# A norm's multiplies moved to GpSimd, input sums moved ahead of the MLP, and the last tokens ended by halves

### What is the reference?

```python
D_MODEL = 2048; BATCH = 8; SEQ = 2048; D_FF = 4 * D_MODEL

def rmsnorm(x, g):
    xf = x.astype(jnp.float32)
    y = xf * lax.rsqrt(jnp.mean(xf * xf, axis=-1, keepdims=True) + NORM_EPS)
    return (y * g.astype(jnp.float32)).astype(x.dtype)
...
        mix = jnp.concatenate([fox.reshape(B, S, FOX_W), swa.reshape(B, S, SWA_Q_W)], axis=-1) @ w_out[l]
        x = x + gt_a * rmsnorm(mix, g_post_mix[l])

        # ---- channel mixing: squared-ReLU MLP ----
        h = rmsnorm(x, g_pre_mlp[l]) * (1.0 + sc_m) + sh_m
        y = jnp.square(jax.nn.relu(h @ w_up[l])) @ w_down[l]
        x = x + gt_m * rmsnorm(y, g_post_mlp[l])
```

### What does the change do?

- The second norm of token tile 2 (its `p2`): the 16 products with the root go from VectorE to GpSimd, without the feature scale `Av`; ScalarE, which shifted by a bias and wrote `h2`, now also scales by `Av`. The root is written to `accs[1]` in SBUF instead of a PSUM bank, since GpSimd reads it.
- The sums for the first MLP unit on VectorE: before, A, two weight sums and half of B stood behind blocks 9 and 10 of the last tile's out projection, and the rest (half of B, C, D, E and three weight sums) behind it. Now A, all five weight sums, B and C stand behind blocks 9 to 15, four at a time, the rest in the last; D and E stand behind it.
- The end of the first token half: 18 blocks at three a unit and then two a unit, where there were 16 (the fifth unit with four) and then two; the buffers for the residual are two from block 8 on, where they were eight until block 16. One wait of ScalarE is for block 7 instead of 15.
- The end of the last tokens: the total of the second tile's squares is made before that of the first, and ScalarE makes its root before it squares the last block of the first tile. The 32 blocks run over all features of the second tile and then of the first, instead of tile by tile within a feature block. Each is loaded and stored singly instead of in pairs.

The diff, cut to its core:

```diff
--- before.py
+++ after.py
@@ -667,7 +667,8 @@
     def sbank(s):
         return bank[(5, 6, 7)[s % 3]]
 
-    FC = list(range(64))
+
+    POOL_HALF = (5,)
 
 
@@ -1144,7 +1145,7 @@
             act.wait_ge(*at("total", s))
             act.activation(out=b[:, :], in_=b[:, :], func=AF.Ln, bias=EPS, scale=1.0 / D).then_inc(*up("ln2", s))
             act.wait_ge(*at("ln2", s))
-            act.activation(out=b[:, :], in_=b[:, :], func=AF.Exp, scale=-0.5).then_inc(*up("root", s))
+            act.activation(out=(accs[1] if s in POOL_HALF else b)[:, :], in_=b[:, :], func=AF.Exp, scale=-0.5).then_inc(*up("root", s))
 
         def norm_group(t, m):
             for what, i in GROUP[m]:
@@ -1160,11 +1161,12 @@
                         act.wait_ge(*at("mixw", 7, 3))
                     square(Y[t % 2][:, i, :], accs[1], i == 0, (t, 1, i))
                 else:
-                    act.wait_ge(*at("y2", t, i))
+                    pooled = 2 * t + 1 in POOL_HALF
+                    act.wait_ge(*(at("pool_mul", t, i) if pooled else at("y2", t, i)))
                     if t == 2 and i == 0:
                         act.wait_ge(*at("out", 2 * KC + 3))
                     act.activation(out=h2w[:, i, :] if t == 2 else mix[:, i, tok(t)], in_=Y[t % 2][:, i, :], func=AF.Identity,
-                                   bias=col(modT, 48 + i)).then_inc(*up("h2", t, i))
+                                   bias=col(modT, 48 + i), scale=Av[:, 2, i:i + 1] if pooled else 1.0).then_inc(*up("h2", t, i))
 
         for t in range(1, NT):
             for m in range(KC):
@@ -1379,7 +1381,7 @@
                     ins.then_inc(*(up("tmp", t, i)))
                     dve.wait_ge(*(at("tmp", t, i)))
                     dve.tensor_tensor(out=y[:, i, :], in0=bank[4][:, :], in1=x[:, i, :], op=ALU.add).then_inc(*up("x1", t, i))
-                elif what == "p2":
+                elif what == "p2" and 2 * t + 1 not in POOL_HALF:
                     if i == 0:
                         dve.wait_ge(*at("root", 2 * t + 1))
                     if i % 4 == 0:
@@ -1387,6 +1389,11 @@
                     ins = dve.scalar_tensor_tensor(out=y[:, i, :], in0=y[:, i, :], scalar=Av[:, 2, i:i + 1], in1=sbank(2 * t + 1)[:, :],
                                                    op0=ALU.mult, op1=ALU.mult)
                     ins.then_inc(*up("y2", t, i))
+
+        early = [lambda p=p: sum_in(dve, 0, "A", p) for p in range(8)]
+        for i in (3, 4, 1, 6, 7):
+            early.append(lambda i=i: weight_sum(dve, 0, i))
+        early += [lambda w=w, p=p: sum_in(dve, 0, w, p) for w in "BC" for p in range(8)]
 
         for t in range(1, NT):
             for m in range(KC):
@@ -1397,14 +1404,9 @@
                     dve.wait_ge(*at("x1", t - 1, mm))
                     dve.tensor_scalar(out=Y[t % 2][:, mm, :], in0=bank[i % 4][:, :], scalar1=col(wob, mm), scalar2=None,
                                       op0=ALU.add).then_inc(*up("out_y", i))
-                if t == NT - 1 and m == 9:
-                    for p in range(8):
-                        sum_in(dve, 0, "A", p)
-                if t == NT - 1 and m == 10:
-                    weight_sum(dve, 0, 3)
-                    weight_sum(dve, 0, 4)
-                    for p in range(4):
-                        sum_in(dve, 0, "B", p)
+                if t == NT - 1 and m >= 9:
+                    for f in early[4 * (m - 9):4 * (m - 8) if m < KC - 1 else None]:
+                        f()
 
         mlp_vector(dve)
 
@@ -1476,6 +1478,13 @@
             for what, i in GROUP[m]:
                 if what == "p1" and i:
                     add(accs[1], (t, 1, i))
+                if what == "p2" and 2 * t + 1 in POOL_HALF:
+                    if i == 0:
+                        pool.wait_ge(*at("root", 2 * t + 1))
+                    if i % 4 == 0:
+                        pool.wait_ge(*at(f"x1s{i // 4}", t))
+                    b = Y[t % 2][:, i, :]
+                    pool.tensor_tensor(out=b, in0=b, in1=accs[1][:, :], op=ALU.mult).then_inc(*up("pool_mul", t, i))
 
         for t in range(1, NT):
             for m in range(KC):
@@ -1637,45 +1646,46 @@
 
     def finished(n):
 
-        if 65 <= n < 70:
-            return range(3 * (n - 65), 3 * (n - 64) + (n == 69))
-        return range(16 + 2 * (n - 70), 18 + 2 * (n - 70)) if 70 <= n < 78 else ()
+        if 65 <= n < 71:
+            return range(3 * (n - 65), 3 * (n - 64))
+        return range(18 + 2 * (n - 71), 20 + 2 * (n - 71)) if 71 <= n < 78 else ()
 
     def last_group(n):
         return UNITS[n][0] == "D" and UNITS[n][2] == 3
 
     def xs_of(c):
-        return xslot[c % 8 if c < 16 else c % 2]
+        return xslot[c % 8 if c < 8 else c % 2]
 
     def xs_sem(c):
-        i = c % 8 if c < 16 else c % 2
+        i = c % 8 if c < 8 else c % 2
         return f"x{'AB'[i // 4]}{i % 4}"
 
     def xs_before(c):
-        return c - 8 if c < 16 else (8 + c % 2 if c < 18 else c - 2)
-
-    xlast = [mixF[:, 2 * i:2 * i + 2, 0, :] for i in range(8)] + [B["xsC"][:, i, :, :] for i in range(2)] + [B["xsR"][:, i, :, :] for i in range(2)]
-
-    def x_sem(m):
-
-        return f"xr{m // 4 if m < 10 else 3}" if m < 12 else f"xB{m - 12}"
-
-    def x_in(m):
-        return at(x_sem(m), "last", (3, 7, 9, 11)[min(m // 4 if m < 10 else 3, 3)] if m < 12 else m, 1)
-
+        return c % 2 if c < 10 else c - 2
+
+
+    BLOCKS = [(m, 1) for m in range(KC)] + [(m, 0) for m in range(KC)]
     IN_BANK = [c for c in range(32) if c % 3 == 2]
+    xlast = [mixF[:, i, 0, :] for i in range(16)] + [B["xsC"][:, i, h, :] for i in range(2) for h in range(2)] + [B["xsR"][:, i, h, :] for i in range(2) for h in range(2)]
 
     def x_bank(c):
         return bank[(2, 3, 4, 5, 6, 7)[IN_BANK.index(c) % 6]]
 
-    def x_sbuf(c):
-        return xlast[c // 2 % 12][:, c % 2, :]
+    def last_block(c):
+        m, hf = BLOCKS[c]
+        return y_at(m)[:, hf, :]
 
     def x_added(c):
 
         return at("last", c) if c in IN_BANK else at("fin", "last", c)
+
+    def x_sem(c):
+
+        return f"xr{c // 8 if c < 20 else 3}" if c < 24 else f"x{'AB'[(c - 24) // 4]}{c % 4}"
+
+    def x_in(c):
+        return at(x_sem(c), "last", c if c >= 24 else 23 if c >= 20 else min(c // 8 * 8 + 7, 19))
 
     def sum_in(dve, Tt, what, p):
         if Tt == 0 and what == "A" and p == 0:
@@ -1783,7 +1793,7 @@
         def extra(n):
             w = sets(n + 1)
             if n == 0:
-                pe.wait_ge(*at("y2", 2, KC - 1))
+                pe.wait_ge(*at("root", 5))
                 totals(6, accs[0], w["W"], at("sq_added", 3, 0, KC - 1))
             if n == 7:
                 pe.wait_ge(*at("hidden", n - 1, "22"))
@@ -1817,8 +1827,8 @@
                 product(n, i, range(8))
                 if i == 6:
                     extra(n)
-        for s in (10, 11):
-            totals(s, accs[s - 10], bank[s - 10], at("sq_added", NU - 1, ("22", "11")[11 - s]))
+        for s, ij in ((11, "22"), (10, "11")):
+            totals(s, accs[s - 10], bank[s - 10], at("sq_added", NU - 1, ij))
 
     def mlp_scalar(act, square):
         def relu_square(n, ij, src, mid):
@@ -1857,7 +1867,7 @@
             for i in add_x(n - 1):
                 act.wait_ge(*at("x1late", i))
                 if i == 0:
-                    act.wait_ge(*at("total", 5))
+                    act.wait_ge(*at("h2", 2, KC - 1))
                 square(Y[1][:, i, :], accs[1], i == 0, (3, 1, i))
             for i in norm_in(n - 1):
                 act.wait_ge(*at("pool_mul", "h2", i))
@@ -1882,7 +1892,7 @@
                 if (Tt, g, j) == (0, 0, 2):
                     act.wait_ge(*at("h2st2", 3))
                 if Tt and g == 0 and j in (6, 7):
-                    act.wait_ge(*at("fin", 15))
+                    act.wait_ge(*at("fin", 7))
                 relu_square(n, "12", b["Z"], m3)
                 act.wait_ge(*at("prod", n, 2))
                 act.wait_ge(*at("hidden", n, "12"))
@@ -1895,17 +1905,17 @@
                 for ij in ("12", "21", "22"):
                     tail_square(n, ij)
             roots(n)
+        root(11, bank[1][:, :], bank[1][:, :])
         tail_square(NU - 1, "11")
-        for s in (10, 11):
-            root(s, bank[s - 10][:, :], bank[s - 10][:, :])
+        root(10, bank[0][:, :], bank[0][:, :])
         for c in IN_BANK:
             i = IN_BANK.index(c)
-            act.wait_ge(*x_in(c // 2))
+            act.wait_ge(*x_in(c))
             if i >= 6:
                 act.wait_ge(*at("last", IN_BANK[i - 6]))
             elif i >= 2:
                 act.wait_ge(*at("c11", NU - 1))
-            act.activation(out=x_bank(c)[:, :], in_=x_sbuf(c), func=AF.Copy).then_inc(*up("x_bank", c))
+            act.activation(out=x_bank(c)[:, :], in_=xlast[c % 24], func=AF.Copy).then_inc(*up("x_bank", c))
 
     def mlp_vector(dve):
         def y_free(n):
@@ -2010,14 +2020,8 @@
                 for what in "ABCDE":
                     sum_in(dve, 1, what, staged(n))
 
```

(67 more changed lines are left out.)

### What does the profiler show before the change?

How to read it: one execution, slowest core, us unless ns; L and a number is a source line. 1 busy time by engine, 2 the same in 40 slices (tenths; PEclk the granted TensorE clock), 3 DMA queues, 4 the chain that set the end, 5 groups by cost and what they waited for, 6 DMA issues and landing times.

```text
span 2850.8 us, 46022 instructions; the slowest of 8 cores (2834.8 to 2850.8 us)
## 1 busy us (share of the span) xinstructions
PE 2652.6 (93%) x13744; PEld 1268.8 (45%) x14000; DVE 1928.0 (68%) x3100; ACT 1023.7 (36%) x1682; POOL 609.5 (21%) x707
## 2 busy tenths in 40 slices
PE   3899999999999999998999999999989999999994
PEld 1456444565444443343444444444434444444441
DVE  1434564345555466988778778779898677777786
ACT  2212443655555344444142141244430320411443
POOL 1010100000001255544200000005554000000046
PEclk9999999999999999889999999999999999999997
DMA  9986665434437333455766666567767555555575
GB/s 217 206 137 118 110 100 96 82 71 69 85 67 135 88 119 119 149 103 108 134 111 118 119 114 113 89 119 155 167 144 164 88 89 88 86 87 89 89 155 170
DMA packets 100239, 332.67 MB, mean 117 GB/s; under 512 B 11776, under 2 KB 17152, under 8 KB 93472
## 3 DMA queue, kind: packets, MB, share of 16 engines
q0 software_dynamic: 58320, 211.97, 45.2%
q1 hardware_dynamic: 41680, 117.75, 12.6%
HBM read 496.47 MB, written 45.15 MB: 190 GB/s over the span
## 4 chain that ended last, share of the span: by engine, by line
PE 79%; DVE 6%; issue 4%; DMA 4%; ACT 3%; POOL 2%; DVEq 0%; another core or an unknown queue 0%; ACTq 0%; POOLq 0%; SPq 0%
PE bank L1765 49%; PE bank L760 10%; PE bank L952 6%; PE bank L773 4%; DMA rmod<-wMA 3%; PE bank L893 2%; PE bank L874 2%; PE bank L894 2%; POOL acc L1456 2%; PE bank L939 1%; DVE bank L1314 1%; PE bank L845 1%; DVE ws L1716 1%; PE bank L726 1%; DMA rsh<-wMB 1%
## 5 line engine op out<-in xcount | busy, mean ns | idle before, releaser
L1765 PE MATMUL bank<-mix,ws 128*128 128x512 bf16 x2508 | 571.6, 383 | 12.6 <-DVE uv L1979 9.4
L1716 DVE TENSOR_TENSOR ws<-raw 128x1024 bf16<-128x1024 bf16 x640 | 466.4, 769 | 12.0 <-DMA raw<-wD 9.5
L1765 PE MATMUL bank<-h,ws 128*128 128x512 bf16 x2003 | 453.4, 379 | 2.5
L1765 PEld LDWEIGHTS bank<-mix,ws 128*128 128x128 bf16 x2560 | 251.9, 99 | 321.8 <-issue 44.7
L760 PE MATMUL bank<-hT,ring 128*128 128x512 bf16 x1434 | 361.7, 379 | 4.5 <-DVE sq L1232 1.7
L1765 PEld LDWEIGHTS bank<-h,ws 128*128 128x128 bf16 x2048 | 200.4, 98 | 241.7
L1083 ACT ACTIVATE Pb<-bank,Ctok 128x512 bf16<-128x512 f32 (+1 forms) x320 | 193.5, 623 | 260.3 <-DVE bank L1314 252.3
L1456 POOL TENSOR_TENSOR acc<-acc,sq 128x512 f32<-128x512 f32 x180 | 233.3, 1296 | 198.1 <-ACT sq L1127 182.0
L1877 ACT ACTIVATE m<-bank 128x512 f32<-128x512 f32 x128 | 75.8, 592 | 544.2 <-PE bank L1765 544.2
L952 PE MATMUL bank<-mix,WO 128*128 128x512 bf16 x1001 | 243.3, 398 | 7.3 <-DVE Y L1352 3.0
L760 PEld LDWEIGHTS bank<-hT,ring 128*128 128x128 bf16 x1472 | 139.2, 98 | 152.1 <-issue 7.5
(11 more groups left out here) (215 smaller groups left out, 3639.0 us busy)
## 6 DMA issues: line engine op xcount, KB each, us to landing
raw<-wU POOLq DMA_DIRECT2D x128, 512.0 KB, 6.0
raw<-wD POOLq DMA_DIRECT2D x128, 512.0 KB, 6.0
ring<-wMB POOLq DMA_DIRECT2D x64, 512.0 KB, 6.4
ring<-wA POOLq DMA_DIRECT2D x34, 512.0 KB, 5.8
Y<-xP SPq DMA_DIRECT2D x16, 1024.0 KB, 6.3
x1s<-Y SPq DMA_DIRECT2D x16, 1024.0 KB, 3.9
outP<-y SPq DMA_DIRECT2D x64, 256.0 KB, 5.0
xstA<-xP SPq DMA_DIRECT2D x8, 1024.0 KB, 17.4
```

Source lines behind the costliest of these rows:

```text
L1716: dve.tensor_tensor(out=ws[i][:, :], in0=w[:, a, :], in1=w[:, b, :], op=op).then_inc(*up("wsum", n, i))
L1765: ins = pe.matmul(bank_of(n, i)[:, :], lhsT=w[:, p * 128:p * 128 + 128], rhs=rhs, start=first and p == pairs[0], stop=end and p == pairs[- ...
```

### How long did it take before?

| | before |
|---|---|
| time, median of 3 runs | 2871.85 us (2871.6 to 3042.71) |
| the profiled execution's own time | 2852.29 us |
| its span, slowest core (core 2) | 2850.8 us |
| spans of the 8 cores | 2834.8 to 2850.8 us |
| mean granted TensorE clock of the cores | 0.976 to 0.987 |
| busy: TensorE, VectorE, ScalarE, GpSimd | 2652.6 (93%), 1928.0 (68%), 1023.7 (36%), 609.5 us (21%) |
| TensorE's waits from 1120 to 1300 us | 6.2 us for `sum34`, 1.7 us for `m3`, 0.9 us for `sum134` |
| chain that ended last | TensorE 79%, VectorE 6%, DMA 4%, ScalarE 3%, GpSimd 2% |

### What was expected?

Bound at two short seams: TensorE waiting for VectorE's sum in the first MLP unit, and GpSimd's gapless additions in the last block. 2871.85 + 3.5 - 1.4 = 2874 us, range 2862 to 2882.

### Did it help?

Run time stayed within half a per cent, up by 0.22%.

The kernel with the change takes 2876.32 us (median of 11 runs), the kernel before, measured beside it, 2869.65 us. The ratio is 1.0022, with a 95% interval from 1.0012 to 1.0031: slower by 3 to 9 us, about 6.3 us. That is less than the 2% from which a change is called faster or slower here, but the interval leaves 1 out, on the slow side.

A forecast was written before the change was run, and what follows sets the result against it.

The forecast's parts named there:

- The chain: Out projection's end: GpSimd's 16 products, additions and ScalarE waits total 33.8 us, putting ScalarE's copy near 1215, TensorE near 1217.
- round trip: In each last norm group ScalarE waits for GpSimd's last product, shifts and squares before GpSimd adds: about 1.5 us, five times.
- The first term: Out projection's end into the first MLP unit: TensorE resumes near 1217 instead of 1213, some 3.5 us lost.
- slow sums: Before the first MLP unit: VectorE's sums moved early are slow while GpSimd works; eight took 7.55 us.
- sums put ahead: Before the first MLP unit: leaving only D and E for later would by itself give back TensorE's 6.2 us wait.
- The end: Last block: about 1 us remains from multiplies starting 3.3 us sooner, plus 0.4 from storing blocks singly: 1.4 us gained.
- The stalls: Last block: ScalarE's copies stand behind the first half's root, so VectorE stalls after three blocks and GpSimd with it.
- The step that does not fit: Last block: GpSimd's additions bound it, running without a gap from 2815.31 to the last stores, 1.23 us each.
- The finer finish: Finish of the first tile in finer steps: taken as zero.
- The other side: Whole kernel: GpSimd and ScalarE overlap better, the copy is in time, 6.2 and 1.4 us come back: about 2864 us.

### Why was the prediction right, and which of its sizes were off?

**The measured outcome and its cause.** The change makes the kernel slower by 0.22% (0.12% to 0.31%), about 6.3 us. The cause is the 16 products of the norm on GpSimd. The MLP runs in 128 units of seven products; in the first one, unit 0, TensorE needs ScalarE's copy of the first product before its fourth ("product 5"), and VectorE's sum `sum34` before its fifth ("product 2"). With the change, the way from the MLP's first product to this product 2 grew from 13.7 to 26.6 us. With the 16 products alone put back on VectorE, and all else as changed, that way took 13.0 us and the kernel was faster than before, at a ratio of 0.9976 (0.9966 to 0.9987).

**The chain was the one foreseen.** The prediction said that GpSimd's products, its additions between them, and a round trip to ScalarE in each group put ScalarE's copy of the first product behind them, and that TensorE, which had waited for VectorE, would wait for that copy. The trace has it so: a wait of 15.44 us for the copy, where 6.17 us for VectorE's sum stood before. With ScalarE squaring first, which takes the round trips out of GpSimd's chain, product 5 came 7 us sooner.

**The time was met in part by luck.** The forecast change was +3.5 - 1.4 = 2.1 us; the measured one is about three times that, 6.3 us. The forecast time, 2874 us, is only 2.3 us off because it was counted from 2871.85 us, and the kernel before, measured again beside the change, took 2869.65. The terms that were too small also have opposite signs: on die 1 (cores 4 to 7, whose granted clock was the same before and after) the loss up to product 2 was 12.7 us, and against it stand 2.7 us over the next eight units and 2.6 at the end. The range of 20 us would have held any change from -10 to +10 us.

**The first term was too small: 3.5 us foreseen, 9.1 measured on the core that the prediction read, 12.7 on die 1.** On core 2, counted from the norm's root, product 2 was foreseen about 38.4 us behind it (1217 less 1178.6). It came 43.3 us behind it (1222.28 less 1178.99), 4.9 more, and before it had been 34.2 (1212.86 less 1178.64). The 4.9 us are made up as follows.

- GpSimd's last product ended 37.3 us behind the root (1216.24) instead of 33.8. A product was taken as 1.24 us, read where VectorE was at other work; here the 16 took 23.5 us in their five rows (5.07, 4.26, 4.27, 4.25 and 5.65), 1.47 each instead of 1.24, 3.7 us more in all. The round trip was sized well: 1.5 us foreseen, 1.63 measured.
- The copy started 1.9 us behind that instead of 2.5.
- From the copy's start to product 2 it took 4.2 us (1218.09 to 1222.28) instead of 2. The product of TensorE between them was taken as 2.3 us and took 3.57.

The view of stretches on core 5 after shows the granted clock (the columns are busy time of TensorE, weight loads, VectorE, ScalarE and GpSimd, then the clock, the DMA share and GB/s):

```profile
1188.69:1196.10 7.41, 5.33 (x25) 2.25 (x23) 7.41 (x8) 2.96 (x4) 5.78 (x5) 1.00 0.55 150
1196.30:1211.70 15.40, 0.00 (x0) 0.00 (x1) 15.40 (x20) 7.73 (x11) 12.14 (x9) 0.63 0.58 180
1211.73:1215.30 3.57, 3.57 (x9) 1.39 (x10) 3.47 (x6) 0.00 (x0) 2.21 (x3) 0.50 0.80 263
```

The clock fell from full to half (from 2.4 to 1.2 GHz) while TensorE stood still, and eight matmuls then took 3.57 us instead of 1.89. The kernel before pays this once as well, behind its own wait, but there it falls on product 2 itself and so does not delay its start; the sum had left this out.

**The base of that term was read on a core with a lowered clock.** The other 3.6 of the 12.7 us are on the side of before. The same view of the kernel before, from about the root to about the MLP's start, for core 2, which the prediction read, and for core 5:

```profile
1178.60:1198.00 19.40, 19.31 (x74) 8.05 (x74) 18.92 (x31) 13.92 (x23) 6.46 (x5) 0.81 0.41 122
```

```profile
1175.50:1192.40 16.90, 16.90 (x77) 7.55 (x76) 16.90 (x30) 12.38 (x21) 7.69 (x5) 0.97 0.40 117
```

At a granted clock of 0.81 TensorE ended the out projection 19.5 us behind the root on core 2, and 17.0 us behind it on die 1; product 2 followed 34.2 and 30.7 us behind the root. With the change GpSimd's chain sets this time, and it is 43.3 us on both. So a core on which TensorE ran slower hid a part of what the slower chain would cost.

**There was more than one hold.** The prediction named ScalarE's copy as what holds TensorE and told of VectorE's slow sums in passing. With the copy moved ahead the way took 24.6 to 25.0 us, and TensorE waited 13.57 us for VectorE's sum. With VectorE's last 16 sums cut to nearly nothing it took 25.2 to 26.1 us, and TensorE waited 14.49 us for the copy. Neither alone gives back more than 2 of the 13 us. With both it took 14.0 to 14.5, but then TensorE waited 5.98 us for GpSimd's last addition, ahead of a total later in the same unit, and up to product 2 of unit 8 only 1.2 of the 10.1 us lost so far were back (143.1 us against 144.3 with the change and 134.2 before). So the length of GpSimd's chain costs the time, through three holds that stand side by side. With the products back on VectorE that way took 133.8 us.

**The slow sums were read and not used in the sum.** The prediction noted that eight sums took 7.55 us beside GpSimd. The view of one line shows the length of single sums (min, median and longest, in ns), first in the kernel with the change on core 5 from 1164 to 1214 us, then in the one with the products back on VectorE on core 5 from 1180 to 1206 us, the sums made since its root:

```profile
L1702 DVE TENSOR_TENSOR mix<-mix x32: 409/617/1490, 1165.1 to 1210.9; 128x512 bf16<-128x512 bf16 x32
L1702 DVE TENSOR_TENSOR sC<-mix x8: 407/1480/1487, 1189.1 to 1199.2; 128x512 bf16<-128x512 bf16 x8
```

```profile
L1702 DVE TENSOR_TENSOR mix<-mix x24: 405/408/413, 1182.8 to 1202.4; 128x512 bf16<-128x512 bf16 x24
L1702 DVE TENSOR_TENSOR sC<-mix x8: 405/408/409, 1190.7 to 1197.0; 128x512 bf16<-128x512 bf16 x8
```

A sum of 0.41 us takes up to 1.49 when GpSimd is in the middle of a product. So the work that the change brought forward ran at a third to a half of its pace (five sums in 6.0 us against 1.75, sixteen in 11.8 against 5.4) for as long as the work that it had moved to GpSimd ran. The prediction also held that the sums put ahead would by themselves give back TensorE's wait of 6.2 us. With the products on VectorE and the sums ahead, TensorE still waited 4.49 us for `sum34`, and the way was 0.7 us shorter than before; what the sums put ahead give with the products on neither engine was not tried.

**What came back.** Of the 12.9 us by which the way from the MLP's first product to product 2 grew, 2.7 came back over the first eight units. In the kernel before, product 2 ran at half clock there (3.57 us, on core 5; 2.96 with the change), and TensorE had waits of its own that the later start shortens (11.5 us for ScalarE's copies up to 1330 us on core 5, against 10.3 with the change over the same units); how the 2.7 us divide was not tried. The two ends then gave the rest.

**The end was worth more than foreseen, and for another reason: 1.4 us foreseen, 2.6 measured.** The stalls were foreseen rightly: VectorE waits 3.64 us for the residual's copy and GpSimd 1.99 us, and GpSimd's last addition comes only 0.4 us sooner behind the last product (36.6 us against 37.0). The step that does not fit is that GpSimd sets the end: the gain is six times what its last addition gained. The view of the DMA from 2800 us, forty equal slices of 2 us, shows another limit, for core 5 before and after, whose first totals at the end start 4.6 us apart (2800.49 and 2805.13):

```profile
DMA  0000398999999999999400000000000000000000
GB/s 0 0 0 0 130 249 297 343 346 379 381 395 391 356 350 352 337 385 402 157 1 0 0 0 0 0 0 0 0 0 0 0 0 0 0 0 0 0 0 0
```

```profile
DMA  0000019789999999999980000000000000000000
GB/s 0 0 0 0 0 55 305 245 265 387 395 341 390 398 403 378 351 357 345 333 289 17 0 0 0 0 0 0 0 0 0 0 0 0 0 0 0 0 0 0
```

The 16 DMA engines are full for nearly the whole end, with 10.5 MB of stores and loads (32 and 8 blocks of 256 KB), mostly at 340 to 400 GB/s. On the profiled core the first store is issued 8.9 us behind the last product's end (2840.04 less 2831.17) instead of 12.5 (2817.89 less 2805.36), 3.7 us sooner, and from that store to the end it is 34.0 us instead of 32.9: the queue starts sooner and takes about as long. That the DMA sets this end is read from these lines; it was not tried by itself, and neither were the earlier root, the order of the blocks and the single stores one by one. With both ends changed alone the end was shorter by the same 2.5 us, and the ratio 0.9983 (0.9973 to 0.9993).

**The finer finish** of the first token half was foreseen as zero. It shows -0.6 us after and the same with the ends alone, within a scatter of 3 us between cores: no effect that these runs can tell.

**The other side was rightly held for less likely.** The prediction's way to a gain was that the copy comes before TensorE needs it and the whole 6.2 us come back with the 1.4. With the products on VectorE the copy is in time and the kernel takes 7 us less than before, but the 6.2 us are not how: TensorE's wait is still 4.49 us there. The end accounts for 2 to 3 of the 7 us and the first unit for 0.7; the rest lies in stretches that differ as much between cores, and was not traced.

### What carries over to other kernels?

Before work is moved to GpSimd, look at what stands behind its results in the order of the other engines: here ScalarE's copy for TensorE stood behind squares and shifts that waited for GpSimd, and 16 products put TensorE back by 13 us. Price VectorE's 16-bit sums and GpSimd's work together, not each from a stretch where it ran alone: 0.41 us became up to 1.49. When a wait for one engine is found, ask which engine would have ended it a microsecond later, and measure some units further on: here taking away either of two holds gave at most 2 of 13 us, and with both away a third one kept most of the loss. And read the lengths for a forecast on a core whose granted clock was not lowered; here the choice of core was worth 3.6 of 12.7 us.

### What did the runs show of the hardware?

**GpSimd and VectorE block each other, in both directions.** While GpSimd multiplied, VectorE's sums went one for each GpSimd instruction: three products of GpSimd took 4.27 us and three sums of VectorE beside them 4.30. GpSimd was slower too: four products took 5.65 us beside the sums, and 4.93 where the sums were cut down, 1.41 against 1.23 each. The Trainium skill, page "SBUF — State Buffer", section "Who interferes with whom", says that a VectorE instruction with two SBUF inputs contends with a GpSimd instruction that reads SBUF, that the pair of ports they share is an exclusive lock, and that the order of issue decides who blocks. The one-for-one pace here agrees with it.

The unexpected part is how long GpSimd can be kept out. View of one line: kernel before, core 5, 1194 to 1210 us; then the kernel with the products back on VectorE, core 5, 1195 to 1206 us:

```profile
L1456 POOL TENSOR_TENSOR acc<-acc,sq x2: 1272/6633/11994, 1194.4 to 1206.6; 128x512 f32<-128x512 f32 x2
```

```profile
L1458 POOL TENSOR_TENSOR acc<-acc,sq x2: 1263/4554/7846, 1196.1 to 1204.1; 128x512 f32<-128x512 f32 x2
```

In each the first of the two additions is the long one and the second takes the usual 1.27 us. The first one took 11.99 us, to 1206.43, while VectorE made 28 sums of B, C, D and E and two weight sums one behind another with hardly a gap, the last of which ended at 1205.31. With fewer sums in a row, 21, it took 7.85 us, to 1203.91, and the last of those sums ended at 1202.78. Both times the addition ended 1.1 us behind VectorE's row, less than the length of one addition. GpSimd's recorded spans are rough, but the DMA issue behind the additions, on the same engine, also came only at 1207.79. Why the two engines alternate in one place and VectorE keeps its turn in the other, these runs do not show.

**TensorE at half clock behind a wait.** On core 5, behind 15.4 us without a matmul the granted clock was 0.50 for 3.57 us, and behind a wait of 6.6 us in the kernel before as well; eight matmuls took 3.57 us each time and 1.89 at full clock. In the kernel with the products back on VectorE they took 3.57 us behind a wait of 4.49.
